# A transformer layer on eight cores: own rows loaded first, small set-up products and norms reordered, gate chunks dealt out anew

### What does this kernel compute?

```python
h = rms_norm(x, ln_mix_g[l])
proj = h @ w_in[l]
qa, ka, va, cq, ckv, kpe, qc, kc, vc, ga, gb, gc = jnp.split(proj, offsets, axis=-1)
ya = diff_attention(qa, ka, va, positions, table_a, ...)      # 4 heads, two maps each
yb = mla_attention(cq, ckv, kpe, positions, ...)              # 8 heads; queries from rms_norm(cq) @ w_uq
yc = swa_sink_attention(qc, kc, vc, positions, table_c, ...)  # 8 heads, window 128
merged = (jax.nn.sigmoid(ga) * (ya @ p_a[l])
          + jax.nn.sigmoid(gb) * (yb @ p_b[l])
          + jax.nn.sigmoid(gc) * (yc @ p_c[l]))
x = x + merged @ w_o[l]
x = x + conv_ffn(rms_norm(x, ln_ffn_g[l]), w_up[l], conv_w[l], conv_b[l], w_down[l])
```

### What does the change do?

The own rows come first on SyncE's queue, in two halves, each scaled and used as it lands. The query chunks of A stand ahead of the two small products, which VectorE also handles after them; positions and constants load behind the first units. The norms run in the order C, A, B; A's has a buffer of its own, `rs_qa`. The gate chunks move: three instead of four before the sums of x, one behind those, 21 before B's queries instead of 24 and three among these. In the part after, B's second half of queries stands ahead of the projection of C.

```diff
 PLAN = (...
-        + [("gc", c, UNIT) for c in range(4)] + [("kvc", q, UNIT) for q in range(2)]
-        + [("gc", c, UNIT) for c in range(4, KC)] + [("g" + b, c, UNIT) for b in "ab" for c in range(KC)]
-        + [("uq", 0, 8 * B_QD)] + [("ka", g, UNIT) for g in range(2)] + [("pc", p, UNIT) for p in range(4)]
-        + [("uq", 1, 8 * B_QD)] + [("ka", g, UNIT) for g in range(2, 4)] ...
+        + units_of(GATES[:GATES_1 + 1]) + [("kvc", q, UNIT) for q in range(2)]
+        + units_of(GATES[GATES_1 + 1:GATES_2]) + [("uq", 0, 8 * B_QD)] + units_of(GATES[GATES_2:])
+        + [("ka", g, UNIT) for g in range(2)] + [("uq", 1, 8 * B_QD)] + [("pc", p, UNIT) for p in range(4)]
+        + [("ka", g, UNIT) for g in range(2, 4)] ...
-NORM_QA, NORM_CQ, NORM_QC, ... = 0, 1, 2, ...
+GATES_1, GATES_2 = 3, 21
+NORM_QC, NORM_QA, NORM_CQ, ... = 0, 1, 2, ...
+        rs_qa = sb("rs_qa", [P, 3, 4 * T], F32, early)
 # SyncE
-            sp.dma_start(pos[:], t["pos"]).then_inc(s("pos_in"), 16)
-            sp.dma_start(const[:], t["const"]).then_inc(s("const_in"), 16)
-            sp.dma_start(reach, t["reach"]).then_inc(s("const_in"), 16)
+            for i in range(2):
+                c = slice(4 * i, 4 * i + 4)
+                sp.dma_start(h_own[:, c], t["xT"][:, c, OWN]).then_inc(s(f"own_in{i}"), 16)
             for u in range(STREAMED):
                 ...
+                if u == 0:
+                    sp.dma_start(pos[:], t["pos"]).then_inc(s("pos_in"), 16)
+                if u == 1:
+                    sp.dma_start(const[:], t["const"]).then_inc(s("const_in"), 16)
+                    sp.dma_start(reach, t["reach"]).then_inc(s("const_in"), 16)
 # TensorE
+            for i in range(4):
+                whole("qa", i, h_own, ("own_h", {0: 1, KC // 2: 2}) if i == 0 else None)
             pe.wait_ge(s("small_in"), 16)
             ...
-            pe.wait_ge(s("own_h"), 1)
-            for kind, count in (("qa", 4), ("qc", 4), ("cq", 2)):
+            for kind, count in (("qc", 4), ("cq", 2)):
                 ...
-            for n in range(4):
+            for n in range(GATES_1):
                 gate(n)
             ...
             mirrored(0)
+            gate(GATES_1)
             ...
             mirrored(1)
-            norm_sums(NORM_QA, rs[:, 1, :], 4, cn("blk64"))
+            norm_sums(NORM_QC, rs[:, 1, :], 4, cn("blk64"))
             gate(4)
+            pe.wait_ge(s("n_ss_read"), NORM_QA)
+            norm_sums(NORM_QA, rs_qa[:, 1, :], 4, cn("blk64"))
+            for n in (5, 6):
+                gate(n)
             pe.wait_ge(s("c_nk"), 1)
             ...
+            for n in (7, 8, 9):
+                gate(n)
             pe.wait_ge(s("n_ss_read"), NORM_CQ)
             norm_sums(NORM_CQ, rs[:, 1, :], 2, cn("ones"), together=True)
-            for n in (5, 6):
-                gate(n)
-            pe.wait_ge(s("n_ss_read"), NORM_QC)
-            norm_sums(NORM_QC, rs[:, 1, :], 4, cn("blk64"))
-            for n in (7, 8, 9, 10):
-                gate(n)
             ...
             queries_b(0)
+            for n in (21, 22):
+                gate(n)
             norm_sums(NORM_QB, rs[0:B_QD, 1, :], 4, cn("blk_b", 0, B_QD), B_QD)
+            gate(23)
             ...
+            queries_b(1)
             projected("c", y_c)
-            queries_b(1)
 # ScalarE
-            act.dma_start(h_own[:], t["xT"][:, :, OWN]).then_inc(s("own_in"), 16)
+            act.dma_start(masks_c[:], t["masks_c"]).then_inc(s("c_late_in"), 16)
+            act.dma_start(pos_near, ...).then_inc(s("c_late_in"), 16)
             ...
+            norm_square(NORM_QC, qc, 4)
             ...
-            norm_square(NORM_QA, qa[:], 4)
-            norm_root(NORM_QA, 4)
-            norm_square(NORM_CQ, lq[:], 2)
+            norm_square(NORM_QA, qa[:], 4, rs=rs_qa, after=0)
+            norm_root(NORM_QC, 4)
+            norm_root(NORM_QA, 4, rs=rs_qa)
             ...
+            norm_square(NORM_CQ, lq[:], 2, after=NORM_QC + 1)
             norm_root(NORM_CQ, 1)
-            norm_square(NORM_QC, qc, 4)
-            norm_root(NORM_QC, 4)
 # VectorE
+            for i in range(2):
+                c = slice(4 * i, 4 * i + 4)
+                dve.wait_ge(s(f"own_in{i}"), 16)
+                V.tensor_tensor(h_own[:, c], h_own[:, c], over(sm("g_mix")[:, c], [P, 4, T]), ALU.mult).then_inc(s("own_h"), 1)
+            chunk_out("qa", 0, qa[:, 0, :])
+            chunk_out("qa", 1, qa[:, 1, :])
             dve.wait_ge(s("pos_in"), 16)
             ...
+            chunk_out("qa", 2, qa[:, 2, :])
+            chunk_out("qa", 3, qa[:, 3, :])
             dve.wait_ge(s("start_sums"), 2)
             ...
+            norm(NORM_QC, qc, [sm("g_cq")] * 4, inv=1.0 / C_HD, lacking=True, between=(lambda: gate(4),))
             ...
+            norm(NORM_QA, qa[:], [sm("g_aq")] * 4, inv=1.0 / A_HD, lacking=True, between=(lambda: gate(5), lambda: gate(6)),
+                 rs=rs_qa)
+            for n in (7, 8, 9):
+                gate(n)
             ...
             norm(NORM_CQ, lq[:], [sm("g_q")[:, c:c + 1] for c in range(2)], inv=1.0 / 256, together=True,
-                 lacking=True, between=(lambda: gate(5),))
+                 lacking=True)
```

More of the change, by code:

```diff
@@ L70, with units_of @@
 DN_LAG, ACTS = 3, 6
+GATES = [("g" + b, c) for b in "cab" for c in range(KC)]
+GATES_1, GATES_2 = 3, 21
+def units_of(chunks):
+    return [(kind, c, UNIT) for kind, c in chunks]
 PLAN = ([("qa", c, UNIT) for c in range(4)] + [("qc", c, UNIT) for c in range(4)] + [("cq", c, UNIT) for c in range(2)]
-        + [("gc", c, UNIT) for c in range(4)] + [("kvc", q, UNIT) for q in range(2)]
-        + [("gc", c, UNIT) for c in range(4, KC)] + [("g" + b, c, UNIT) for b in "ab" for c in range(KC)]
-        + [("uq", 0, 8 * B_QD)] + [("ka", g, UNIT) for g in range(2)] + [("pc", p, UNIT) for p in range(4)]
-        + [("uq", 1, 8 * B_QD)] + [("ka", g, UNIT) for g in range(2, 4)] + [("lat", q, 4 * LAT) for q in range(2)]
+        + units_of(GATES[:GATES_1 + 1]) + [("kvc", q, UNIT) for q in range(2)]
+        + units_of(GATES[GATES_1 + 1:GATES_2]) + [("uq", 0, 8 * B_QD)] + units_of(GATES[GATES_2:])
+        + [("ka", g, UNIT) for g in range(2)] + [("uq", 1, 8 * B_QD)] + [("pc", p, UNIT) for p in range(4)]
+        + [("ka", g, UNIT) for g in range(2, 4)] + [("lat", q, 4 * LAT) for q in range(2)]
         + [("va", g, UNIT) for g in range(4)]
@@ L125 @@
 N_CONST = sum(n for _, n in CONST.values())
-GATES = [("g" + b, c) for b in "cab" for c in range(KC)]
 CHUNKS = ([("qa", c) for c in range(4)] + [("qc", c) for c in range(4)] + [("cq", c) for c in range(2)]
-          + GATES + [("uq", h) for h in range(4)]
-          + [("pc", c) for c in range(KC)] + [("uq", 4 + h) for h in range(4)]
+          + GATES[:GATES_2] + [("uq", h) for h in range(4)] + GATES[GATES_2:] + [("uq", 4 + h) for h in range(4)]
+          + [("pc", c) for c in range(KC)]
           + [("p" + b, c) for b in "ab" for c in range(KC)]
@@ L140, in last_unit @@
     return UNIT_OF[kind, i // SHARED.get(kind, 1)]
-NORM_QA, NORM_CQ, NORM_QC, NORM_QB, NORM_SUB, NORM_FFN = 0, 1, 2, 3, 5, 6
+NORM_QC, NORM_QA, NORM_CQ, NORM_QB, NORM_SUB, NORM_FFN = 0, 1, 2, 3, 5, 6
 class Chain:
@@ L239, in layer @@
         st = ExitStack()
+        early = ExitStack()
+        rs_qa = sb("rs_qa", [P, 3, 4 * T], F32, early)
+        early.close()
         qf = sb("qf", [P, 4, T], F32, st)
+        sb("beside_qf", [P, 2 * 4 * T], F32, st)
         rs = sb("rs", [P, 4, 4 * T], F32, st)
@@ L246, in layer @@
         bias_c = sb("bias_c", [P, C_HEADS, 2 * P], F32, st)
-        sb("to_xs_end", [P, 8192 - 520 - 2080 - 96 - 768 - 384 - 768 - 2048], F32, st)
+        sb("to_xs_end", [P, 8192 - 3 * 520 - 2080 - 96 - 768 - 384 - 768 - 2048], F32, st)
         h_bias_c = sb("h_bias_c", [16, 2 * P], F32, st)
@@ L619, in scores_c @@
                     pe.wait_ge(s("c_probs"), 1)
+                else:
+                    pe.wait_ge(s("n_ss_read"), NORM_CQ + 1)
                 for hh in (0, 2, 1, 3):
@@ L648, in _ @@
             scores_c(0)
-            for n in (11, 12, 13):
+            for n in (10, 11, 12):
                 gate(n)
@@ L653, in _ @@
             for b in range(2):
-                ins = mm(ps[1][:, 1024 + b * 16:1024 + (b + 1) * 16], probs_ch[:, b * P:(b + 1) * P], mix[:], b == 0,
+                ins = mm(ps[1][:, 1024 + b * 16:1024 + (b + 1) * 16], probs_ch[:, b * P:(b + 1) * P], mix[0:16], b == 0,
                          True)
@@ L658, in _ @@
             scores_c(1)
-            for n in (14, 15, 16):
+            for n in (13, 14):
                 gate(n)
             values_c(0)
+            for n in (15, 16):
+                gate(n)
+            flips_c(1)
             for n in (17, 18):
                 gate(n)
-            flips_c(1)
+            values_c(1)
             for n in (19, 20):
-                gate(n)
-            values_c(1)
-            for n in (21, 22, 23):
                 gate(n)
@@ L712, in _ @@
```

(128 more changed lines are left out.)

### What does the profiler show before the change?

How to read it: one execution, slowest core, us unless ns; L and a number is a source line. 1 busy time by engine, 2 the same in 40 slices (tenths; PEclk the granted TensorE clock), 3 DMA queues, 4 the chain that set the end, 5 groups by cost and what they waited for, 6 DMA issues and landing times.

```text
span 637.1 us, 8966 instructions; the slowest of 8 cores (621.7 to 637.1 us)
## 1 busy us (share of the span) xinstructions
PE 532.9 (84%) x3610; PEld 467.6 (73%) x3610; DVE 300.6 (47%) x736; ACT 188.7 (30%) x335; POOL 36.8 (6%) x30
## 2 busy tenths in 40 slices
PE   1658857898997999999787578867898899999995
PEld 0658647787997899998146544664488899999994
DVE  1257654631763754501374673443532444455554
ACT  0152235132334112110344120431330244444352
POOL 0051000002003021110000000000000000000000
PEclk9979887999898999999678879797897888889898
DMA  7698412556106020211300004000009999999200
GB/s 221 208 251 285 139 35 86 185 169 218 61 26 207 1 67 1 67 34 30 110 1 0 3 0 132 2 1 0 0 20 316 332 332 336 326 342 374 101 2 34
DMA packets 25621, 80.52 MB, mean 126 GB/s; under 512 B 2564, under 2 KB 6992, under 8 KB 25064
## 3 DMA queue, kind: packets, MB, share of 16 engines
q1 hardware_dynamic: 20496, 74.84, 35.0%
q10 hardware_dynamic: 5080, 5.08, 3.5%
HBM read 79.37 MB, written 0.54 MB: 125 GB/s over the span
## 4 chain that ended last, share of the span: by engine, by line
PE 71%; DVE 13%; DMA 8%; ACT 3%; issue 3%; ACTq 1%; DVEq 0%
PE ps L485 68%; DMA raw<-in_units 5%; PE ps L494 4%; DMA h_own<-in_xT 3%; DVE ps L1752 1%; DMA probs<-in_pos_row 1%; ACT probs_c L1012 1%; ACTq L1142 0%; DVE pmix L1771 0%; DVE rs L1495 0%; DVE att L1576 0%; DVE stat L1847 0%; DVE pmix L1855 0%; DVE ps L1786 0%; DVE ps L1575 0%
## 5 line engine op out<-in xcount | busy, mean ns | idle before, releaser
L485 PE MATMUL ps<-w_hi,hT 128*128 128x256 f32 (+1 forms) x688 | 128.5, 288 | 4.1 <-DVE rs L1499 2.5
L485 PEld LDWEIGHTS ps<-w_hi,hT 128*128 128x128 f32 x688 | 109.8, 195 | 5.2 <-DVE rs L1499 3.4
L485 PE MATMUL ps<-w_lo,hT 128*128 128x256 f32 (+1 forms) x344 | 98.3, 286 | 0.0
L485 PE MATMUL ps<-h_own,raw 128*128 128x130 f32 x544 | 71.9, 296 | 21.6 <-DVE h_own L1386 10.1
L485 PEld LDWEIGHTS ps<-h_own,raw 128*128 128x128 f32 x544 | 69.8, 210 | 23.3 <-DVE h_own L1386 10.2
L485 PEld LDWEIGHTS ps<-w_lo,hT 128*128 128x128 f32 x344 | 67.4, 196 | 0.0
L485 PEld LDWEIGHTS ps<-hf,raw_y 128*128 128x128 f32 x384 | 49.7, 210 | 2.9 <-issue 2.2
L485 PE MATMUL ps<-hf,raw_y 128*128 128x130 f32 x384 | 50.0, 295 | 2.0 <-DVE hf L1888 2.0
L485 PE MATMUL ps<-w_hi,aT 128*128 128x512 f32 x88 | 35.3, 447 | 3.2 <-DVE aT L1901 3.2
L363 POOL TENSOR_TENSOR w_lo<-raw,w_hi 128x1024 fp32r<-128x1024 f32 (+1 forms) x10 | 21.9, 2203 | 200.8 <-ACT w_hi L933 200.8
L485 PEld LDWEIGHTS ps<-hf,raw_x 128*128 128x128 f32 x224 | 28.8, 206 | 0.6
(11 more groups left out here) (322 smaller groups left out, 837.4 us busy)
## 6 DMA issues: line engine op xcount, KB each, us to landing
raw<-in_units SPq DMA_DIRECT2D x66, 512.0 KB, 4.7
raw_y<-in_units SPq DMA_DIRECT2D x39, 512.0 KB, 17.9
raw_x<-in_units SPq DMA_DIRECT2D x25, 512.0 KB, 19.1
xs<-in_xT SPq DMA_DIRECT2D x4, 1024.0 KB, 15.8
wide<-tvec ACTq DMA_DIRECT2D x1, 1024.0 KB, 18.0
raw<-in_units SPq DMA_DIRECT2D x2, 384.0 KB, 3.6
raw<-in_units SPq DMA_DIRECT2D x2, 320.0 KB, 3.7
h_own<-in_xT ACTq DMA_DIRECT2D x1, 520.0 KB, 17.2
```

Source lines behind the costliest of these rows:

```text
L485: return pe.matmul(o, a, b, start=start, stop=stop, skip_group_check=True)
```

### How fast was the old version?

| what | before |
|---|---|
| time, median of 3 runs | 637.91 us (636.87 to 656.05) |
| profiled execution's own time | 638.97 us |
| its span, slowest core (of 621.7 to 637.1) | 637.1 us |
| TensorE busy, matmul | 532.9 us (84%) |
| VectorE busy | 300.6 us (47%) |
| ScalarE busy | 188.7 us (30%) |
| DMA, mean over the span | 126 GB/s |
| TensorE busy, 0 to 20 us | 2.18 us, granted clock 1.00 |
| TensorE busy, 20 to 40 us | 15.40 us, granted clock 0.83 |
| TensorE busy, 40 to 60 us | 13.12 us, granted clock 0.91 |
| TensorE busy, 60 to 80 us | 17.47 us, granted clock 0.91 |
| TensorE busy, 80 to 100 us | 9.26 us, granted clock 0.74 |
| TensorE busy, 100 to 120 us | 17.34 us, granted clock 0.92 |

### What was predicted before the run?

TensorE's waits, not its products, were taken to lie on the path up to the first attention scores. Savings of 6 + 2 + 10 = 18 us off 637.9 us gave a forecast of 620 us, between 610 and 631.

### Faster or slower?

The kernel now needs 0.62% more time.

Over 20 runs of each, the changed kernel took 644.58 us (median) and the kernel before 640.36 us: the ratio is 1.0062, with a 95% interval of 1.0038 to 1.0085. It became slower by a little over half a per cent, where 620 us was forecast. Executions in which the cores of one die showed a lower granted clock and a longer time are left out of all ratios, of the times of the experiments and of the medians on other chips. The experiments ran on two other chips, on which the kernel before took 629.4 and 629.1 us (medians); so times are compared as ratios to the kernel before on the same chip.

What follows compares the result with a forecast made beforehand.

Steps and rivals of the forecast that it cites:

- The own rows sent first let the queries start near 10 us, and about 6 us of that last: Before the first attention scores: own rows sent first, in halves, start queries near 10 us instead of 19.8; 6 us credited.
- The first half: First part of the own-rows claim, at the kernel's start: the queries start near 10 us instead of 19.8 us.
- The second half: Second part of the own-rows claim: about 6 us lasts, as weights and x then pace the stretch.
- The starved transfers cost time that the change gives back: Slices from about 22 to 26 us, at 15 and 23 GB/s: these with the ramps around them are the 6 us credited.
- A gate chunk fills the wait for the sums of x, 2 us: TensorE's 2.5 us wait for the sums of x: one gate chunk, 2.7 us long, fills about 2 us.
- Second buffer and moved chunks save about 10 us of 17.5 us: TensorE's norm and windowed-key waits, 17.5 us together: the second buffer and moved gate chunks fill about 10 us.
- The wait before the second norm's sums: TensorE's wait there was forecast to stay, since VectorE reads the first norm only after the windowed keys; no separate size.
- All that follows starts earlier by as much: After the early waits: everything later starts earlier by the summed gain, so 18 us come off 637.9 us.
- The way to a slower end, at 643 us: Small products behind four query chunks delay the bias table's store, making ScalarE's x scaling 6 us later; norm gain lost.
- The norm gain: About 10 us from filled norm and key waits; the slower way has it lost to VectorE's stricter order.
- the 0.28: The predicted chance that the changed kernel's time is within 2% of the time before.
- the likeliest case: The changed kernel ends faster, chance 0.68; the predicted time is 620 us.

### Why was the prediction wrong?

The kernel became 0.62% slower (the ratio is 1.0062; medians 644.58 against 640.36 us), where 18 us less were forecast. The main cause is the new place of the small set-up products. The bias table's product went behind four query chunks; ScalarE, which works in program order, stores that table before it scales x. The store was issued at 27.8 us instead of 19.5, and so x began at 37.4 us instead of 29.0 us (medians of the cores), although its first columns were in before that: with x put first ScalarE began it at 21.7 us. With only ScalarE's order turned round, x first and the table's store after it, the changed kernel took 0.9858 of the time before (0.9754 to 0.9963) and reached the products of the windowed keys 8.0 us earlier than the full change; that is more than the loss, as x then began 7 us earlier than in the kernel before, too. With the whole start put back as it was, and the norms and gate chunks left as changed, the kernel was level with the kernel before (0.9977, 0.9931 to 1.0023), while the full change took 1.0139 (1.0025 to 1.0253) on the same chip.

Point by point:

- *The own rows sent first let the queries start near 10 us, and about 6 us of that last.* The first half came in at half its size: the first query chunk started at 12.2 instead of 17.5 us (medians), 5.3 us earlier where nearly 10 us were estimated. On the profiled core the first half of the own rows was scaled by 8.5 us, and what ended the wait, at 13.9 us, was the first weight unit, queued behind them. The second half failed: the windowed keys started 2.7 us later instead of 6 us earlier. The forecast took weights and x to set the pace after that. But what ended last was the chain through ScalarE's scaling of x and VectorE's copies behind it: TensorE did six chunks and then stood 16.6 us, until a copy that VectorE had queued behind the first scaled columns of x. This is the step that made the forecast wrong in sign.
- *The starved transfers cost time that the change gives back.* The traffic did run on, at 280 GB/s or more until 40 us, but into a stop: it fell to 3 GB/s and less from 45 to 54 us. The dry stretch was moved, not removed.
- *A gate chunk fills the wait for the sums of x, 2 us.* That wait, 2.5 us, was gone; 1.3 us of a new one, for VectorE in the midst of these sums, stood against it.
- *Second buffer and moved chunks save about 10 us of 17.5 us, 12.3 us of norm waits and 5.2 us for the windowed keys.* The 12.3 us were read too widely: only 6.5 us of them lay before C's scores, the rest at B's two halves of queries. TensorE's waits, kernel before from 71.6 to 118.1 us and from 156 to 225 us, and the changed kernel from 156 to 225 us:

```profile
PE ps L485 <- ACT rs L938: 6.5, 3, 5.4
...
PE ps L485 <- ACT rs L938: 5.8, 2, 3.3
...
PE ps L501 <- ACT rs L963: 8.9, 2, 4.5
```

  From the windowed keys to C's scores the median went from 45.5 to 37.8 us with one gate chunk fewer. That chunk was priced at 2.7 us, from a row with a granted clock of 0.69; at 1.00 two take 3.85 us. With 1.9 us for it the gain is 5.8 us, so the term was sized nearly twice too large. The wait before the second norm's sums stayed, as forecast, with 6.5 us. And the gain was given back. From C's scores to B's queries 35.4 us became 34.1 us with two chunks fewer, a loss of 2.5 us: on a core with a granted clock of 1.00 there, as in the profile before, TensorE's waits grew from 1.9 to 3.5 us, 2.06 us of them for the copy of a gate chunk that now stands behind C's maxima (1.95 us on the profiled core, whose clock was 0.90). From B's queries to A's keys 5.6 us became 15.4 us with three chunks more, a loss of 4.1 us. Together that is 0.8 us more, 86.5 against 87.3 us.
- *All that follows starts earlier by as much.* It didn't hold: what was gained up to B's queries was lost at the next wait. There ScalarE squares the queries only after it has split two key units, and these load only when B's query unit and a gate chunk have been used. With the squares put first, that wait of 4.5 us went, A's keys came 3.1 us earlier, and the ratio was 0.9942 (0.9888 to 0.9996).
- *The way to a slower end, at 643 us: the small products delay the table's store, on which ScalarE waits before x.* The delay is what happened, 8.4 us at x where 6 us were put. The norm gain was lost with it, as this way had it, but most of it at B's squares and not by VectorE's order. (637.9 and 6 make 644, not 643.) A time of 643 us is within 2% of the time before, so this outcome had a share of the 0.28 and not of the 0.04 for slower, and the likeliest case left it out. The rows it needed were in the trace before: the store at 21.8 us, x at 30.3 us.

What stays open: what the own rows in halves are worth by themselves, with the small products left ahead of the query chunks, was not run; some 0.9 us of the loss between C's scores and B's queries is in none of the added waits; and why the eight cores' starts differ by up to 7 us within one execution wasn't tried.

### What carries over to other kernels?

When a change puts work behind other work on one engine, follow each of its results through every engine that waits for it in program order; here a product of 1 us held up ScalarE, then VectorE, then TensorE itself. Filling an engine's waits with work that lay elsewhere pays only if the next thing it must wait for also moves: find what that is, such as the ring place of a later load, before summing up the waits. A prefetch ring that runs dry says who frees its buffers, and starting that engine earlier moves the dry stretch unless the rest of its chain comes along.

### What did the runs show of the hardware?

A small store is not small in traffic. From the issue of the 18 KB table's store to that of the transfer that reads it, 1.5 to 2.2 us passed on the three cores of the kernel before where the DMA moved 12 to 67 GB/s meanwhile, 4.4 to 4.7 us on the five with 229 to 335 GB/s, and 5.0 to 7.0 us on the eight cores of the changed kernel with 309 to 354 GB/s. The Trainium skill's page DMA: Bandwidth & Descriptors, section Anatomy of one DMA — SWDGE (gpsimd) path, gives a fixed cost of about 2.0 us for a DMA issued there. This store went by ScalarE's queue, so the figure is no direct match: the 1.5 to 2.2 us are near it, the 5.0 to 7.0 us are not.

The kernel before took about 640, 629.4 and 629.1 us on the three chips. The first is 1.7% longer, more than the change itself moved, and its cores showed a granted clock of 0.89 to 0.90 in the profile before, where most cores of the others had 0.91 to 0.93. Up to A's keys the changed kernel ran alike on the first and another, within 0.8 us; the 9.5 us between its spans (633.5 and 624.0 us, medians of the cores) arose behind them. So a comparison of times has to stay on one chip.
